# A hybrid decoder layer on one core: attention turns put in another order, own keys read where they are made, older keys in a ring of four heads

## The edit

In a turn the work on the three engines is put in another order and further apart. Score i stays first on TensorE; the turning is now of step i-3 and the weighing of i-4, and the pair's rows stand before the weighing. On ScalarE and VectorE the pair comes first; exp is of step i-1 and stands between the two copies of step i-3; the maximum stands last. The loop has 20 turns instead of 19, so each of fronts 1 to 3 takes one pair more.

Scores and weighing read the own group's keys and values in `kT_n` and `vals_n`; only older ones come from HBM. For these `wbuf`'s three slots are cut into four places of keys and four of values, with semaphores of their own. The stores of a group stay, but for the last group's, and only the next group waits for them. The first four heads are asked for before the own keys are stored. `vals_n` and `osq` lie elsewhere, and g_ffn is loaded after the attention.

```
-CHUNKS = 38
+CHUNKS = 33
+HRING = 4
...
-        last += [("head", g * HH + HB * hd + HB - 1) for hd in range(HEADS)]
+        last += [("score", g * HH + HH - 5), ("score", g * HH + HH - 1), ("weigh", g * HH + HH - 1)]
...
-        osq = at("osq", t0 + 4, [P, HB, HALFC])
-        vals_n = at("vals_n", t0, [P, HEADS, HB, VDIM])
+        vals_n = at("vals_n", t0 + 4, [P, HEADS, HB, VDIM])
...
+        osq = at("osq", t0, [P, HB, HALFC])
...
+        def head_keys(g, hd):
+            slot = chunk_no(g, C_HEAD + hd % HRING // 2) % WRING
+            return wbuf[0:QK, slot, hd % 2 * SEQ:(hd % 2 + 1) * SEQ]
+
+        def head_vals(g, hd):
+            return wbuf[:, chunk_no(g, C_HEAD + 2) % WRING, hd % HRING * HALFC:(hd % HRING + 1) * HALFC]
...
             def load_head(g, hd):
-                no, blocks = chunk_no(g, C_HEAD + hd), (g + 1) * HB
...
+
+                n = g * HB
+                if hd < HRING:
+                    released(chunk_no(g, C_HEAD + hd // 2))
                 else:
-                    sp.wait_ge(bank_set, last + 1)
...
+                    sp.wait_ge(score_set, g * HH + HB * (hd - HRING + 1))
+                sp.dma_start(head_keys(g, hd)[:, 0:n * P], keys_d[hd, :, 0:n * P]).then_inc(key_in[hd % HRING], 16)
+                if hd < HRING:
+                    released(chunk_no(g, C_HEAD + 2))
+                else:
+                    sp.wait_ge(weigh_set, g * HH + HB * (hd - HRING + 1))
+                sp.dma_start(head_vals(g, hd)[:, 0:n * VDIM], vals_d[hd, :, 0:n, :].rearrange("p b d -> p (b d)"))\
+                    .then_inc(val_in[hd % HRING], 16)
...
             def front(g):
                 loads(g, 0, C_HEAD)
...
-                sp.wait_ge(vals_stored, 16 * (g + 1))
-                sp.wait_ge(keys_stored, 16 * (g + 1))
-                for hd in range(HEADS):
-                    load_head(g, hd)
-                    if hd == 0:
-                        sp.dma_start(g_ffn[:], w["g_ffn"].to_broadcast([P, D])).then_inc(gffn_in, 16)
-                loads(g, C_O, CHUNKS)
+                if g:
+                    sp.wait_ge(vals_stored, 16 * g)
+                    sp.wait_ge(keys_stored, 16 * g)
+                    for hd in range(HRING):
+                        load_head(g, hd)
+                if g + 1 < NG:
...
+                if g:
+                    for hd in range(HRING, HEADS):
+                        load_head(g, hd)
+                loads(g, C_O, C_A)
+                filled(sp, g, "oT", HB - 1)
+                sp.dma_start(g_ffn[:], w["g_ffn"].to_broadcast([P, D])).then_inc(gffn_in, 16)
+                loads(g, C_A, CHUNKS)
...
                 def heads_out(half):
                     act.wait_ge(weigh_set, g * HH + 8 * half + 8)
+                    act.wait_ge(yc_set, (g + 1) * 4)
...
-                for i in range(HH + 4):
-                    if i >= 11 and (i - 11) % 8 == 0:
-                        heads_out((i - 11) // 8)
-                    if i < HH:
-                        exps(i)
-                    if 2 <= i < HH + 2:
-                        turned(i - 2)
-                    if i < HH + 3:
+                for i in range(HH + 5):
+                    if i < HH + 4:
                         take(work, ROOM["head"])
+                    if i >= 12 and (i - 12) % 8 == 0:
+                        heads_out((i - 12) // 8)
+                    if 3 <= i < HH + 3:
+                        turned(i - 3, 0)
+                    if 1 <= i < HH + 1:
+                        exps(i - 1)
+                    if 3 <= i < HH + 3:
+                        turned(i - 3, 1)
...
-                    if b == 0:
-                        chunk_in(pe, chunk_no(g, C_HEAD + hd))
+                    if b == 0 and g:
+                        pe.wait_ge(key_in[hd % HRING], 32 * (g - 1) + 16 * (hd // HRING + 1))
...
+                    old = g * GT
+                    for c in range(0, old, HALFC):
+                        m = min(HALFC, old - c)
+                        pe.matmul(dst[:, c:c + m], qT[:, hd, tokens(b)], head_keys(g, hd)[:, c:c + m], start=True, stop=True,
                                   skip_group_check=True)
+                    pe.matmul(dst[:, old:n], qT[:, hd, tokens(b)], kT_n[:, hd, 0:n - old], start=True, stop=False,
+                              skip_group_check=True)
...
+                        v = head_vals(g, hd)[:, k * VDIM:(k + 1) * VDIM] if k < g * HB else vals_n[:, hd, k - g * HB, :]
...
-                for i in range(HH + 3):
+                for i in range(HH + 4):
                     if i < HH:
                         score(i)
-                    if 2 <= i < HH + 2:
-                        turn_probs(i - 2, 0)
-                    if i >= 3:
-                        weigh(i - 3)
-                    if 2 <= i < HH + 2:
-                        turn_probs(i - 2, 1)
+                    if 3 <= i < HH + 3:
+                        turn_probs(i - 3, 0)
                     take(work, ROOM["head"])
+                    if i >= 4:
+                        weigh(i - 4)
+                    if 3 <= i < HH + 3:
+                        turn_probs(i - 3, 1)
...
-                for i in range(HH + 3):
+                for i in range(HH + 4):
+                    take(work, ROOM["head"])
                     if i < HH:
                         biggest(i)
-                    take(work, ROOM["head"])
```

More of the change, by code:

```diff
@@ L84, in block_chunks @@
             + [(w["w_ukv"], 0, KVT * D)]
-            + [("head", hd, 0) for hd in range(HEADS)]
+            + [("heads", n, 0) for n in range(WRING)]
             + [(w["w_o"], c, WCHUNK) for c in range(4)]
@@ L90, in block_chunks @@
             + [(w["keys"], 0, PHEADS * PKEYS)])
[L93 to L94 removed]
+C_CQ, C_CKVR, C_CONV, C_UQ, C_UKV, C_HEAD, C_O, C_A, C_B, C_PQ, C_KEYS = 0, 2, 4, 10, 12, 13, 16, 20, 24, 28, 32
+CHUNKS = 33
+HRING = 4
 FOLDS = [("kv", 0), ("kv", 1), ("a", 0), ("a", 1), ("kv", 2), ("kv", 3), ("b", 0), ("b", 1)]
@@ L171, in chunk_arrivals @@
         c = (no - FOLD_CHUNKS) % CHUNKS
-        there[no % WRING] += 32 if no >= FOLD_CHUNKS and C_HEAD <= c < C_O else 16
+        there[no % WRING] += 0 if no >= FOLD_CHUNKS and C_HEAD <= c < C_O else 16
         counts.append(there[no % WRING])
@@ L316, in layer_kernel @@
         sq = at("sq", s0 + 28, [P, LT, GT])
-        g_ffn = at("g_ffn_b", s0 + 28, [P, D])
+        g_ffn = at("g_ffn_b", s0 + 20, [P, D])
         r0 = s0 + 36
@@ L361, in layer_kernel @@
         vals_stored = sem("vals_stored")
+        key_in = [sem(f"key_in{s}") for s in range(HRING)]
+        val_in = [sem(f"val_in{s}") for s in range(HRING)]
         score_set = sem("score_set")
@@ L703, in exps, with turned @@
                                    accum_out=rsum[:, i % HB, i // HB:i // HB + 1]).then_inc(prob_set, 1)
[L705 to L709, removed]
-                        act.wait_ge(turn_set, TURNS[j] + part + 1)
-                        if i >= 2 and part == 0:
-                            act.wait_ge(weigh_set, j - 1)
-                        act.copy(probT[:, i % 2, first:first + m], ps[:, 4, 0:m]).then_inc(pt_set, 1)
+                def turned(i, part):
+                    n, first = key_blocks(g, i) * P, part * HALFC
+                    if first >= n:
+                        return
+                    j, m = g * HH + i, min(n - first, HALFC)
+                    act.wait_ge(turn_set, TURNS[j] + part + 1)
+                    if i >= 2 and part == 0:
+                        act.wait_ge(weigh_set, j - 1)
+                    act.copy(probT[:, i % 2, first:first + m], ps[:, 4, 0:m]).then_inc(pt_set, 1)
                 def heads_out(half):
                     act.wait_ge(weigh_set, g * HH + 8 * half + 8)
+                    act.wait_ge(yc_set, (g + 1) * 4)
                     src = ps[:, 5, :].rearrange("p (q b d) -> p b q d", q=4, b=HB)
@@ L1013, in weigh @@
                     blocks = key_blocks(g, i)
-                    vals = chunk(chunk_no(g, C_HEAD + hd))
+                    if b == 0 and g:
+                        pe.wait_ge(val_in[hd % HRING], 32 * (g - 1) + 16 * (hd // HRING + 1))
                     pe.wait_ge(pt_set, TURNS[g * HH + i + 1])
```

36 lines of the change are left out of this document (15 added, 21 removed).

## The computation

```
h += W_o( headnorm( concat[ MLA(xn), ShortGatedConv(xn) ] ) ),   xn = RMSNorm(h)
h += CrossAttn(RMSNorm(h), RMSNorm(mem))      (4 heads, 256 memory tokens)
h += PEER(RMSNorm(h))                          (128^2 single-neuron experts, product keys)
out = RMSNorm(h)
```

```
s = (einsum('bqhd,bkhd->bhqk', qn, k_nope) + einsum('bqhd,bkd->bhqk', qr, k_rope)) * scale
s = where(kpos <= qpos, s, -inf);  p = softmax(s);  o = einsum('bhqk,bkhd->bqhd', p, v)   # 8 heads
...
u_sel = take(u_experts, eb); a = gelu(einsum('td,thkd->thk', xb, u_sel)) * gb
v_sel = take(v_experts, eb); out = einsum('thk,thkd->td', a, v_sel)      # 8 x 16 experts a token
```

## Where the time went without the edit

| | before |
|---|---|
| median of 3 runs | 3747.82 us (3741.48 to 3748.55) |
| profiled execution, its own time | 3753.38 us |
| its span | 3751.6 us |
| TensorE busy | 2836.9 us (76%) |
| VectorE busy | 2196.0 us (59%) |
| ScalarE busy | 920.8 us (25%) |
| GpSimd busy | 1184.5 us (32%) |
| moved by DMA | 1253.81 MB, mean 334 GB/s |
| mean granted TensorE clock | 0.885 |

### Profiler output for the unedited kernel

One profiled execution on the slowest core, in us unless ns is written; L12 is line 12 of the kernel. 1 busy time (PEld: TensorE's weight loads), 2 busy tenths in 40 slices (PEclk: granted clock), 3 DMA queues, 4 the chain that ended last, 5 costly groups with the idle time before them and its releaser, 6 DMA issues.

```text
span 3751.6 us, 26432 instructions
## 1 busy us (share of the span) xinstructions
PE 2836.9 (76%) x8144; PEld 1493.5 (40%) x8144; DVE 2196.0 (59%) x4988; ACT 920.8 (25%) x2143; POOL 1184.5 (32%) x1051
## 2 busy tenths in 40 slices
PE   6787878668888788678888788678888666675666
PEld 5464465333334354343335354344335222222222
DVE  1012156656655957547665877447565877776665
ACT  1012111352321122342422123342232111112111
POOL 0000003224434333213343334113443444454443
PEclk9898979789999899789999899788999878789898
DMA  4332348779999899669999999668999989999998
GB/s 152 143 124 91 124 188 350 298 286 384 424 427 418 348 355 381 250 237 373 419 425 417 364 399 379 224 208 321 427 427 415 396 360 409 395 395 421 427 427 361
DMA packets 191309, 1253.81 MB, mean 334 GB/s; under 512 B 22336, under 2 KB 33344, under 8 KB 45248
## 3 DMA queue, kind: packets, MB, share of 16 engines
q0 software_dynamic: 147456, 1073.81, 70.7%
q1 hardware_dynamic: 40256, 161.53, 11.3%
q10 hardware_dynamic: 3456, 16.78, 1.1%
HBM read 1230.02 MB, written 22.02 MB: 334 GB/s over the span
## 4 chain that ended last, share of the span: by engine, by line
PE 43%; DMA 28%; DVE 17%; issue 6%; ACT 3%; POOL 2%; DVEq 1%; SPq 0%; ACTq 0%; POOLq 0%
DMA rows<-in_experts,idx 23%; PE ps L838 23%; PE ps L871 7%; DVE rows L1212 5%; PE ps L857 5%; DVE acc_v L1223 2%; DMA wbuf<-in_w_conv 2%; PE ps L994 2%; PE ps L889 2%; POOL rows L553 1%; ACT diag L598 1%; DMA keys_d<-kT_n 1%; DVE nmx L1386 1%; DMA wbuf<-in_w_pq 1%; PE ps L902 1%
## 5 line engine op out<-in xcount | busy, mean ns | idle before, releaser
L838 PE MATMUL ps<-rows,diag 128*128 128x512 f32 x3072 | 1666.2, 688 | 609.0 <-ACT diag L598 608.6
L553 POOL DMA_INDIRECT rows<-in_experts,idx x1024 | 1180.7, 1153 | 2541.3 <-PE ps L838 1882.7
L1212 DVE CUSTOM_DVE_ANT_0 rows<-rows,hn 128x1024 f32<-128x1024 f32 x1024 | 1250.9, 1224 | 738.2 <-DMA rows<-in_experts,idx 726.1
L838 PEld LDWEIGHTS ps<-rows,diag 128*128 128x128 f32 x3072 | 645.7, 219 | 1484.3 <-ACT diag L598 787.0
L598 ACT ACTIVATE diag<-ident,weight 128x128 f32<-128x128 f32 x768 | 280.3, 396 | 1263.1 <-DVE weight L1261 1249.2
L871 PE MATMUL ps<-T,wbuf 128*128 128x256 f32 x1600 | 388.3, 395 | 86.7 <-DMA wbuf<-in_w_conv 44.4
L871 PEld LDWEIGHTS ps<-T,wbuf 128*128 128x128 f32 x1600 | 313.6, 198 | 184.1 <-DMA wbuf<-in_w_conv 50.2
L857 PE MATMUL ps<-wbuf,T 128*128 128x512 f32 x768 | 353.9, 598 | 13.2 <-DMA wbuf<-cross_a 3.7
L1223 DVE SCALAR_TENSOR_TENSOR acc_v<-rows,weight,acc_v 128x1024 f32<-128x1024 f32 x256 | 327.9, 1281 | 0.0
L602 ACT ACTIVATE gelu<-dots 128x2 f32<-128x2 f32 x512 | 104.1, 203 | 699.2 <-DVE dots L1212 697.7
L857 PEld LDWEIGHTS ps<-wbuf,T 128*128 128x128 f32 x768 | 144.8, 191 | 198.4 <-issue 175.8
(11 more groups left out here) (190 smaller groups left out, 1602.3 us busy)
## 6 DMA issues: line engine op xcount, KB each, us to landing
wbuf<-in_w_conv SPq DMA_DIRECT2D x24, 1024.0 KB, 9.2
wbuf<-in_w_o SPq DMA_DIRECT2D x16, 1024.0 KB, 9.1
wbuf<-cross_a SPq DMA_DIRECT2D x16, 1024.0 KB, 9.5
wbuf<-cross_b SPq DMA_DIRECT2D x16, 1024.0 KB, 9.4
wbuf<-in_w_pq SPq DMA_DIRECT2D x16, 1024.0 KB, 9.2
rows<-in_experts,idx POOLq DMA_INDIRECT x1024, 10.2
wbuf<-in_w_xkv SPq DMA_DIRECT2D x8, 1024.0 KB, 9.7
wbuf<-in_w_cq SPq DMA_DIRECT2D x8, 768.0 KB, 9.1
```

Of the source, the lines that this page charges most:

```text
L553: pool.indirect_dma_start(out=rows[n % RR][:], out_offset=None, in_=w["experts"][:, :], in_offset=bass.IndirectOffsetOnAxis(ap=idx[:, b % ...
L838: mm = pe.matmul(ps[:, 6 + half, :], diag[:, m % DIAGS, :], rows[n % RR][:, D + half * HALFC:D + (half + 1) * HALFC], start=(k == 0), stop ...
L1212: dve.tensor_tensor_reduce(out=rows[n % RR][:, 0:D], in0=rows[n % RR][:, 0:D], in1=hn[:, b % 3, :], scale=1.0, scalar=0.0, op0=ALU.mult, o ...
```

## Measured

New time over old: 0.9575, so faster.

The changed kernel takes 3587.14 us (median of 4 runs, 3584.71 to 3592.40) beside 3748.19 us before (4 runs, 3741.48 to 3750.42): a ratio of 0.9575, 95% interval 0.9558 to 0.9592. The gain is 161 us; 175 was forecast, and the time lies 14 us above the predicted 3573, inside the range. The profiled execution took 3592.4 us, its span 3590.6.

The account below looks back on a forecast made before the run. Attention turns were taken as bound by a loop of waits, the tail by transfers. Terms 135 + 15 + 30 + 10 - 9 = 181, less 6 for clock, gave 175 us off 3747.8: 3573 us, range 3540 to 3643, drawn to 3665.

Parts of the forecast that it names:

- The turns, 135: Attention of g = 1 to 3: the new order halves the loop of waits per turn, gaining 36 + 47 + 52 = 135 us.
- What is late next is TensorE itself: Attention turns, once the loop stops being the limit: TensorE's work sets them, 7.8 us a turn for g = 3.
- the ranges named: Expected average from one maximum to the next: 5.5 to 6.3, 6.2 to 7.2, 7.4 to 8.6 us.
- About four turns, over 20 us: Ring of four heads: time left before the matmul needing a head's keys or values, so nothing is late.
- arrive late: Rival: the ring's keys or values come late, twelve later heads at up to 7 us, 84 us back, 3657; chance 0.05.
- The heads of attention, 30: Start of attention, g = 1 to 3: own keys in SBUF let turns start after the group reciprocals, gaining 30 us.
- The tail, 15: Pair work after attention: three more pairs leave the tail at 5.16 us each, gaining 15 us.
- Group 0, 10: Attention of g = 0: its waits for own keys through HBM go, gaining 10 of 15 us.
- the slower rival: Attention: TensorE stays at 1.2 of 2.4 GHz, the kernel loses 30 us, 3778; chance 0.07.
- Head loads, 9: Before attention: loading four heads' older keys and values, 3.9 MB at 418 GB/s, costs 9 us.
- clock, 6: Whole sum: 6 us taken off the gain for a TensorE clock below full.
- the signs that were named: If right: attention DMA share over 0.8, clock 0.9 or more, first score within 2 us of kT copy, DMA waits under 5.

Follow-up runs that it names:

- half the bytes: Changed kernel with gathered expert rows of 4 KB instead of 8, products and sums both using a row's first half; 3213.13 us, one run.
- the order alone: Kernel before with only the new 20-turn order, keys and values as before through HBM; 3749.45 us, ratio 1.0006.
- the new ring with the old order: Changed kernel with the old 19-turn order, own keys and values read in SBUF, older ones in the ring of four heads; ratio 0.9902.
- order and ring: Changed kernel with new order and ring of four heads, but a group's own keys and values going through HBM again; 3600.47 us, ratio 0.9602.

## Afterwards

### Why the prediction was right, and where it was wrong

The profiled execution split by stage. The attention is counted here from the last kT turning to the first turning of its output, head and draining turns included; the second column is the changed kernel's second execution.

| stage | measured | second | forecast |
|---|---|---|---|
| attention, g = 1 to 3 | -169.4 | -173.7 | -165 (135 + 30) |
| tail | -17.0 | -20.5 | -15 |
| g = 0, head and attention | +4.6 | +4.6 | -10 |
| all else | +20.8 | +13.4 | +15 (9 + 6) |
| sum | -161.0 | -176.2 | -175 |

**The turns, 135.** Right in size and mechanism. Counted as the sum counts them, up to the last weighing, from the first score before and from the end of the group roots now, the turns of the three attentions went from 526.3 to 390.2 us, a gain of 136. That the sum is met so closely is in part luck: g = 1 gained 27 instead of 36, g = 2 49 instead of 47, g = 3 60 instead of 52. That the loop went is shown by the chain (2, 5 and 3 maxima in it instead of 15). "What is late next is TensorE itself" holds for g = 3, where 108 of the chain's 147 us are TensorE's; in g = 2 it is 59 of 132, with 38 on VectorE and 26 on ScalarE; in g = 1 it is 53 of 133, with 34 on VectorE and 34 on the rows' transfers, and there half the bytes saved 6 to 9 us. No run took TensorE's work away, and none VectorE's but for the group roots. The distances (6.37, 6.06, 7.29) lie just outside the ranges named (5.5 to 6.3, 6.2 to 7.2, 7.4 to 8.6): above in g = 1, which has no second turning and gained least, below in the others.

**To whom the 135 belong** was put wrongly. The sum gave them to the order and charged 9 to the ring. The runs say, from first score to last weighing of the three attentions: the order alone 8, the new ring with the old order nothing (distances as before), order and ring 145. "About four turns, over 20 us" was right for the new ring; that the old ring had one turn and the order takes just that one was not seen. The rival "arrive late" had the right mechanism and too small a price: in the order-alone kernel it takes nearly all of the gain back, not 84.

**The heads of attention, 30.** Mis-sized: 18. The group roots now end 12.3, 14.6 and 14.2 us behind the last kT turning, where the first score stood 20.7, 19.7 and 18.9 us behind it. "The turns start where the group roots end" also left out that the pair's products now stand ahead of the maximum, and that the old wait was not idle for VectorE. Beside the old order, own keys and ring were worth what the sum has for them (38.7 us in the three attentions and 9.3 in g = 0 by stage, some 37 in all); on top of order and ring, own keys read in SBUF are worth 13 to 19 us, g = 0 included. What covered the gap is a term that the sum did not have, and so luck: from the last weighing to the first turning of the output it was 57.2 us in the three groups and is 42.1 (42.8 with the order alone). 136, 18 and 15 make the 169 of the table.

**The tail, 15.** The 5.16 us a pair were read from the window that ends 11.6 us early; to the span's end it is 5.24. Four pairs left the tail, not three.

**Group 0, 10: the term that failed.** The waits for own keys did go: with the old order its head and attention took 36.0 and 35.0 us instead of 45.3. But the order, counted as a gain or nothing there, costs 14.9: it was weighed only against the pairs of g = 1 to 3, and g = 0 has none. The clock falls with the order (0.50 to 0.59 over the turns in the traces that have it here, 0.84 to 0.89 for the stage in those that don't); why these turns hold the lower level is open. It is the mechanism of the slower rival, in the one group where it was not looked for.

**Head loads, 9, and clock, 6.** Not told apart from what two executions of one kernel differ by. Of the signs that were named, the DMA share in attention (0.91, 0.95, 0.86), the first score (at 699.21 in g = 1, right at the end of the kT copy) and the scores' missing waits for transfers came as said; the clock of 0.9 did not in g = 1 (0.85).

### What to carry to other kernels

Before work is moved a turn later, work out for every buffer in which turn it is freed then and in which the next load must have landed; a deeper order needs a ring that is freed in time for it, and here either alone gave the turns little or nothing. A wait that goes is worth only what was not done in its shadow: look at what the other engines did meanwhile. Price a new order also in the stages that have none of the work it was meant to hide.

### What was not expected of the hardware

- TensorE stayed at 1.2 GHz (granted clock 0.50) for 38.6 us in which it was busy for 33.85, in group 0 with the new order; eight more matmuls ahead of these turns ran at 1.00 and did not keep it there.
- A DMA share of 0.95 at 363 GB/s did not set the time of the attention of g = 2: with half the bytes the share was 0.61 and the stretch as long (131.73 and 132.17 us). At a share of 0.91 in g = 1 half the bytes did save 6 to 9 us, so the share alone told neither.
- One reciprocal of 128x512 takes VectorE 3.35 us, nearly three products of a pair (1.22).
